# First loads of three stages issued one stage earlier in a hybrid decoder step

## The edit

The buffers and semaphores of the prompt's first two pairs, of six inputs of the latent stage and of the mixing stage's first tile are taken ahead of the stage before theirs. The projection's SyncE program issues the prompt's fifteen first loads behind the stores of its eighth tile, when those that they read have landed, and ahead of the stores of its ninth tile. The prompt's SyncE program begins with six latent loads. These get two semaphores of their own: one for the four page tables, on which the index arithmetic waits, and one for the query rows and their weights, on which the first matmuls wait; the other nine loads stay in the latent stage. The mixing stage's first two loads go behind the weight loads at the end of the window stage.

```diff
 def project(nc, t, ident):
...
                 load_angles(i * P + P)
+            for name in ("kr_t", "kn_t", "q_t", "v"):
+                sp.wait_ge(st[name], 16 * PROMPT_TILES)
+            t["pairs"].load_shared(sp)
+            for n in range(2):
+                t["pairs"].load_scored(sp, n)
+                t["pairs"].load_values(sp, n)
             store(TILES, (TILES - 1) * P)
...
 class PromptPairs:
-    def __init__(self, nc, t, sb, sem):
+    def __init__(self, nc, t, ctx):
...
-        self.bias = [[sb(f"bias{u}{h}", [P, SEQ]) for h in range(2)] for u in range(2)]
...
 def attend_prompt(nc, t, ident):
...
-        pairs = PromptPairs(nc, t, sb, sem)
+        pairs = t["pairs"]
+        pairs.bias = [[sb(f"bias{u}{h}", [P, SEQ]) for h in range(2)] for u in range(2)]
...
-                pairs.load_shared(sp)
-                for n in range(2):
-                    pairs.load_scored(sp, n)
-                    pairs.load_values(sp, n)
+                t["latent"].load(sp, t)
...
+class LatentInputs:
+    def __init__(self, nc, ctx):
...
+        self.row_pages, self.row_part = sb("row_pages", [P, CHUNKS * DEC_BATCH], I32), sb("row_part", [P, 1])
+        self.block_pages, self.block_part = sb("block_pages", [P, 4 * CHUNKS * DEC_BATCH], I32), sb("block_part", [P, 1])
+        self.q_nope, self.w_uk_blocks = sb("q_nope", [NOPE, HEADS, N_SAMPLE]), sb("w_uk_blocks", [NOPE, HEADS, BLOCKS - 1, P])
+        self.pages_known, self.q_in = nc.alloc_semaphore("lat_pages_known"), nc.alloc_semaphore("lat_q_in")
+
+    def load(self, sp, t):
+        for dst, name in ((self.block_pages, "block_pages"), (self.block_part, "c_block_part"), (self.row_pages, "page_rows"), (self.row_part, "c_page_part")):
+            sp.dma_start(dst[:, :], t[name]).then_inc(self.pages_known, 16)
+        sp.dma_start(self.q_nope[:, :, :], t["q_t"][:, 0:NOPE, SEQ:SEQ + N_SAMPLE].rearrange("h e n -> e h n")).then_inc(self.q_in, 16)
+        sp.dma_start(self.w_uk_blocks[:, :, :, :], t["w_uk_blocks"]).then_inc(self.q_in, 16)
...
 def attend_latent(nc, t, ident):
...
-        N_IN = 15
+        N_IN = 9
...
-                load(block_pages[:, :], t["block_pages"])
-                load(block_part[:, :], t["c_block_part"])
-                load(row_pages[:, :], t["page_rows"])
-                load(row_part[:, :], t["c_page_part"])
-                load(q_nope[:, :, :], t["q_t"][:, 0:NOPE, sample].rearrange("h e n -> e h n"))
-                load(w_uk_blocks[:, :, :, :], t["w_uk_blocks"])
...
-                pe.wait_ge(inputs_in, 16 * N_IN)
+                pe.wait_ge(q_in, 32)
                 for cb in range(BLOCKS - 1):
                     for h in range(HEADS):
...
                     last.then_inc(q_made, 1)
+                pe.wait_ge(inputs_in, 16 * N_IN)
...
-                dve.wait_ge(inputs_in, 16 * N_IN)
+                dve.wait_ge(pages_known, 16 * 4)
                 v_.tensor_scalar(block_index[:, :], block_pages[:, :], float(BLOCK_ROWS), block_part[:, 0:1], ALU.mult, ALU.add).then_inc(indexed, 1)
                 v_.tensor_scalar(row_index[:, :], row_pages[:, :], float(PAGE // TILES_CHUNK), row_part[:, 0:1], ALU.mult, ALU.add).then_inc(indexed, 1)
+                dve.wait_ge(inputs_in, 16 * N_IN)
...
 class MixWeights:
...
+        self.o, self.x = sb("o", [P, D_MODEL]), sb("x", [P, D_MODEL])
...
 def load_mix_weights(sp, t):
...
         sp.dma_start(dst, src).then_inc(m.loaded, 16)
+    sp.dma_start(m.o[:, :], t["o_cat"][0:P, :]).then_inc(m.o_in, 16)
+    sp.dma_start(m.x[:, :], t["x_all"][0:P, :]).then_inc(m.x_in, 16)
...
 def mix_and_route(nc, t, ident):
...
-                sp.dma_start(o[:, :], t["o_cat"][0:P, :]).then_inc(o_in, 16)
-                sp.dma_start(x[:, :], t["x_all"][0:P, :]).then_inc(x_in, 16)
...
 def program(nc, t, phases):
...
+            if phase is project:
+                latent_ctx = ctx.enter_context(ExitStack())
+                prompt_ctx = ctx.enter_context(ExitStack())
+                t["latent"], t["pairs"] = LatentInputs(nc, latent_ctx), PromptPairs(nc, t, prompt_ctx)
             t["phase_sems"] = []
             phase(nc, t, ident)
+            if phase is attend_prompt:
+                prompt_ctx.close()
+            if phase is attend_latent:
+                latent_ctx.close()
```

More of the change, by code:

```diff
@@ L436, with sb, sem @@
 class PromptPairs:
-    def __init__(self, nc, t, sb, sem):
+    def __init__(self, nc, t, ctx):
+        def sb(name, shape):
+            return ctx.enter_context(nc.sbuf_tensor(f"b_{name}", shape, F32))
+        def sem(name):
+            return nc.alloc_semaphore(f"b_{name}")
         self.t = t
@@ L738, with sb @@
 SLOTS = 3
+class LatentInputs:
+    def __init__(self, nc, ctx):
+        def sb(name, shape, dt=F32):
+            return ctx.enter_context(nc.sbuf_tensor(f"lat_{name}", shape, dt))
+        self.row_pages, self.row_part = sb("row_pages", [P, CHUNKS * DEC_BATCH], I32), sb("row_part", [P, 1])
[7 more added lines that the diff above has]
+        sp.dma_start(self.w_uk_blocks[:, :, :, :], t["w_uk_blocks"]).then_inc(self.q_in, 16)
 def attend_latent(nc, t, ident):
@@ L757, in attend_latent @@
         N = REQUEST_PAIRS * CHUNKS
-        row_pages, row_part = sb("row_pages", [P, CHUNKS * DEC_BATCH], I32), sb("row_part", [P, 1])
-        block_pages, block_part = sb("block_pages", [P, 4 * CHUNKS * DEC_BATCH], I32), sb("block_part", [P, 1])
+        given = t["latent"]
+        row_pages, row_part, block_pages, block_part = given.row_pages, given.row_part, given.block_pages, given.block_part
+        q_nope, w_uk_blocks = given.q_nope, given.w_uk_blocks
         row_index, block_index = sb("row_index", [P, CHUNKS * DEC_BATCH], I32), sb("block_index", [P, 4 * CHUNKS * DEC_BATCH], I32)
@@ L762, in attend_latent @@
         turned_pages = [[sb(f"turned_pages{s}{b}", [P, 4, BLOCKS, PAGE]) for b in range(2)] for s in range(SLOTS)]
-        q_nope, q_rope = sb("q_nope", [NOPE, HEADS, N_SAMPLE]), sb("q_rope", [P, HEADS, N_SAMPLE])
-        w_uk_blocks, w_uv = sb("w_uk_blocks", [NOPE, HEADS, BLOCKS - 1, P]), sb("w_uv", [P, 512])
+        q_rope, w_uv = sb("q_rope", [P, HEADS, N_SAMPLE]), sb("w_uv", [P, 512])
         q_blocks = sb("q_blocks", [P, DEC_BATCH, BLOCKS, HT])
@@ L779, in attend_latent @@
         sum_bank, misc = psum("sum_bank", 512), psum("misc", 512)
-        inputs_in, indexed = sem("inputs_in"), sem("indexed")
+        pages_known, q_in, inputs_in, indexed = given.pages_known, given.q_in, sem("inputs_in"), sem("indexed")
         pages_in, rows_in = [sem(f"pages_in{s}") for s in range(SLOTS)], [sem(f"rows_in{s}") for s in range(SLOTS)]
@@ L1086, in __init__ @@
         self.plan, self.earlier = sb("plan", [P, 1 + 4]), sb("earlier", [EXPERTS, P])
-        self.loaded = nc.alloc_semaphore("mix_weights_in")
+        self.o, self.x = sb("o", [P, D_MODEL]), sb("x", [P, D_MODEL])
+        self.loaded, self.o_in, self.x_in = (nc.alloc_semaphore(f"mix_{n}_in") for n in ("weights", "o", "x"))
 def load_mix_weights(sp, t):
@@ L1357, in mix_and_route @@
         ones = sb("ones", [P, P])
-        o, o_n, o_t = sb("o", [P, D_MODEL]), sb("o_n", [P, D_MODEL]), sb("o_t", [P, KC, P])
-        x, x_mid = sb("x", [P, D_MODEL]), sb("x_mid", [P, D_MODEL])
+        o, x, o_in, x_in = m.o, m.x, m.o_in, m.x_in
+        o_n, o_t = sb("o_n", [P, D_MODEL]), sb("o_t", [P, KC, P])
+        x_mid = sb("x_mid", [P, D_MODEL])
         h, h_t = sb("h", [P, D_MODEL]), sb("h_t", [P, KC, P])
@@ L1390, in mix_and_route @@
         rank_bank = ctx.enter_context(nc.psum_tensor("mix_rank_bank", [P, 512], F32))
-        o_in, x_in = sem("o_in"), sem("x_in")
         o_squared, o_root, o_normed, o_cleared = sem("o_squared"), sem("o_root"), sem("o_normed"), sem("o_cleared")
```

## The computation

```python
def layer(x, ...):                       # x: prompt rows, and sample rows with a past of 8192
    p = rmsnorm(x) @ w_in                # one projection; its columns go to two groups of heads
    q, c_kv, k_rope = latents(p)         # group A: low-rank q and kv latents, rotary key
    o_a = mla_prompt(...)                # group A, prompt: causal softmax, k and v made from the latents
    o_a = mla_sample(...)                # group A, sample: scores against the paged latent cache,
                                         #   past = pool[page_table]; q_lat = q_nope @ w_uk
    o_b = dilated_prompt(...)            # group B: three dilated windows with a distance penalty
    o_b = dilated_sample(...)            # group B, sample: against the last 2048 keys
    x = x + concat(rmsnorm(o_a), rmsnorm(o_b)) @ w_out
    return x + moe(rmsnorm(x))           # top 1 of 4 groups, then top 2 of 8 experts
```

## Where the time went without the edit

| | before |
|---|---|
| median of 3 runs | 1934.85 us (1934.57 to 1945.05) |
| profiled execution, its own time | 1937.88 us |
| its span in the profile | 1936.1 us |
| mean granted clock of TensorE | 0.911 |
| TensorE matmul busy | 1566.3 us (81%) |
| VectorE busy | 563.5 us (29%) |
| ScalarE busy | 419.4 us (22%) |
| GpSimd busy | 227.8 us (12%) |
| HBM, mean over the span | 299 GB/s |

### Its profile

The page is one execution under the profiler, slowest core; times in us unless marked ns, Lnnn a source line. Parts: engine busy times, 40 slices in busy tenths (PEclk is TensorE's granted clock), DMA queues, the critical chain, the costliest instruction groups (busy, mean ns, idle before and its releaser), DMA issues. The chain is left out here.

```text
span 1936.1 us, 28824 instructions
## 1 busy us (share of the span) xinstructions
PE 1566.3 (81%) x11257; PEld 774.3 (40%) x11257; DVE 563.5 (29%) x1698; ACT 419.4 (22%) x893; POOL 227.8 (12%) x280
## 2 busy tenths in 40 slices
PE   6699999599988768887556699839999999989640
PEld 3345445255544345555333355532333333322210
DVE  0222222266666412323222155530110011000016
ACT  1112112155555402222111134300100010000002
POOL 0001100000000056665000000000110010000000
PEclk9799999899999959999777899859999999999875
DMA  9598998432322089988399432278999999999738
GB/s 342 196 310 279 320 307 268 104 64 66 109 88 71 23 270 342 355 312 326 128 413 412 139 125 94 90 305 351 403 407 424 412 403 423 405 408 424 295 113 283
DMA packets 136677, 513.61 MB, mean 265 GB/s; under 512 B 24808, under 2 KB 65448, under 8 KB 106152
## 3 DMA queue, kind: packets, MB, share of 16 engines
q1 hardware_dynamic: 110664, 340.88, 46.9%
q0 software_dynamic: 23520, 166.48, 24.1%
q10 hardware_dynamic: 2384, 4.72, 0.7%
HBM read 462.91 MB, written 116.23 MB: 299 GB/s over the span
## 5 line engine op out<-in xcount | busy, mean ns | idle before, releaser
L405 PE MATMUL a_bank<-a_w_in,a_x_t 128*128 128x512 f32 (+1 forms) x576 | 232.7, 565 | 6.6 <-DVE a_x_t L337 5.9
L830 POOL DMA_INDIRECT lat_turned_pages<-cache_blocks,lat_block_index x128 | 121.3, 947 | 424.0 <-DVE lat_row_index L992 385.4
L1999 PE MATMUL ex_up_bank<-ex_matrix,ex_x_t 128*32 128x512 f32 x1376 | 156.0, 598 | 8.1 <-DMA ex_matrix<-w_up 8.1
L405 PEld LDWEIGHTS a_bank<-a_w_in,a_x_t 128*128 128x128 f32 x576 | 110.1, 192 | 124.0 <-issue 101.0
L1999 PE MATMUL ex_gate_bank<-ex_matrix,ex_x_t 128*32 128x512 f32 x1376 | 153.5, 595 | 0.0
L1517 PE MATMUL mix_bank<-mix_w_out,mix_o_t 128*128 128x512 f32 x288 | 127.6, 602 | 1.8 <-DVE mix_o_t L1694 1.0
L646 ACT ACTIVATE b_scores<-b_scores,b_low 128x256 f32<-128x256 f32 (+7 forms) x128 | 99.1, 775 | 127.2 <-DVE b_low L697 126.5
L891 PE MATMUL lat_sum_bank<-lat_rows,lat_probs_t 128*64 128x128 f32 x1024 | 72.4, 292 | 36.6 <-DVE lat_probs_t L1018 34.3
L598 PE MATMUL b_turn<-ident,b_scores 128*128 128x128 f32 x576 | 86.5, 280 | 15.5 <-ACT b_probs_t L655 10.9
L2024 PE MATMUL ex_gate_bank<-ex_matrix,ex_hidden_t 128*32 128x512 f32 x688 | 92.1, 595 | 2.8 <-DMA ex_matrix<-w_down 1.3
L2024 PE MATMUL ex_up_bank<-ex_matrix,ex_hidden_t 128*32 128x512 f32 x688 | 91.6, 592 | 0.0
(11 more groups left out here) (367 smaller groups left out, 1851.3 us busy)
## 6 DMA issues: line engine op xcount, KB each, us to landing
ex_matrix<-w_gate SPq DMA_DIRECT2D x62, 1024.0 KB, 9.2
ex_matrix<-w_up SPq DMA_DIRECT2D x62, 1024.0 KB, 12.1
ex_matrix<-w_down SPq DMA_DIRECT2D x62, 1024.0 KB, 12.4
sw_v_new<-state_sw_v POOLq DMA_DIRECT2D x32, 1020.0 KB, 15.3
sw_k_new<-state_sw_k POOLq DMA_DIRECT2D x32, 1020.0 KB, 17.9
win_k_t<-window_k_t SPq DMA_DIRECT2D x8, 2560.0 KB
win_v<-window_v SPq DMA_DIRECT2D x8, 2560.0 KB
com_y<-expert_rows SPq DMA_DIRECT2D x16, 512.0 KB, 6.7
```

Of the source, the lines that this page charges most:

```text
L405: last = mm(proj[n][:, 0:width], x_t[:, k, :], w_in[:, k, c0:c0 + width], start=(k == 0), stop=(k == KC - 1))
L830: gp.indirect_dma_start(out=turned_pages[s][b][:, d, :, :].rearrange("p a n -> p (a n)"), out_offset=None, in_=t["cache_blocks"], in_offse ...
L1999: last = mm(banks[p][strip(j), :], x_t[p][:, k, strip(j)], chunk(m, j, k, 0), start=(k == 0), stop=(k == KC - 1))
```

## On the chip

Change in run time: -0.99%.

| | before | after |
|---|---|---|
| median | 1935.66 us (1934.57 to 1945.05, 4 runs) | 1920.09 us (1917.01 to 1922.03, 4 runs) |
| ratio to before | | 0.9901 (95% interval 0.9873 to 0.9929) |
| profiled execution, its own time | 1937.88 us | 1922.03 us |
| its span in the profile | 1936.1 us | 1920.2 us |
| mean granted clock of TensorE | 0.911 | 0.917 |

By the medians the kernel is 15.6 us faster, by the ratio about 1.0% (0.7 to 1.3).

The account below looks back on a forecast made before the run. The prediction took idle waits for first loads at three stage starts as the removable time, the rest untouched: 5.7 + 13.2 + 1.5 = 20.4 us off 1934.85 us, so 1914.5 us, range 1907 to 1924.

Parts of the forecast that it names:

- the forecast of the starts: At three stage starts, idle waits for first loads shrink: prompt 5.7 us, latent about 13.2 us, mixing 1.5 us.
- the sum: Whole kernel: the three savings at stage starts, 5.7 + 13.2 + 1.5 = 20.4 us, or 1.05%.
- a stage starting earlier ends earlier by as much: All three stages: the rest of each is untouched, so the full 20.4 us at the starts comes off the kernel.
- the slower side of the forecast: Projection's end pushed out 14.7 us by prompt loads, latent gain given back: about 1942 us; slower by over 1% given 4%.

## Afterwards

### Why the forecast of the starts held and the sum was 4.8 us too large

The main cause of the measured 15.6 us is the latent stage's start. Before, one signal for fifteen loads held back 64 query matmuls, and the chain from these to the first scores takes 21.1 us in seven of the eight profiles. With the query rows and weights loaded one stage ahead, the time from the prompt stage's last store to the first query matmul fell from 16.8 to 3.3 us. With this part of the change alone the kernel took 1927.52 us beside 1938.07, 10.5 us less.

- *The latent stage: 13.2 us were forecast, because the query matmuls, and not the page gathers, set the first scores.* The size was 13.5 us, and the mechanism holds. With only the queries loaded early and the gathers starting 9.1 us behind them, the first scores still came 22.1 us behind the stage's start. With only the page tables early, they came at 51.1 us, 16.5 us later than before the change. The forecast that the other nine loads land under the query matmuls held too (10.0 of 13.9 us). It did not see that this depends on the query loads, a weight load of 1 MB among them, having gone ahead: with these back in the stage beside running gathers, the last load took 20.4 us from issue to consumer instead of 5.8.
- *The prompt stage: 5.7 of 14.7 us were forecast, because VectorE's zero fills stay and end only 6 us before the loads used to land.* It was 5.9 us, and the fills end the wait as forecast. That the size came so close is in part luck: in two other profiles of kernels that load in the stage the loads landed so that the gain would have been 6.0 and 3.8 us. With the fills moved into the projection as well, the first matmul follows the barrier at once, 8.7 us sooner. The kernel then took 1915.33 us, ratio 0.985 (0.981 to 0.989) to before, but by the medians only 4.8 us less than with the fills in the stage.
- *The sizes of these two.* The rows give 690.20 - 676.75 = 13.45 us and 387.63 - 381.66 = 5.97 us. The forecast took about 0.3 us off each without a reason; the 13.5 and 5.9 us of the runs lie nearer to the plain differences.
- *The projection was forecast to end as before.* Its last tile does take the 36.2 us of before. The loads put off that tile's early stores by up to 12 us, and the queue has caught up before the last ones. So the slower side of the forecast, in which the loads push out the projection's end, did not come.
- *The mixing stage: 1.5 us were forecast, because SyncE is still issuing weight loads.* It was 1.6 us, and 1.6 with this part alone, which no time can show (ratio 1.0, 0.9978 to 1.0021).
- *The step that failed: "a stage starting earlier ends earlier by as much".* The starts came to 21.0 us, but the rest of the kernel does not keep its length. In the pair of profiles the experts stage is 3.6 us longer (564.6 to 568.2), the last sum 2.4, the mixing stage behind its first square 1.1 and the projection 1.7, and the latent stage from its first scores on is 3.5 us shorter, 5.1 us more in all. The latent piece goes with the granted clock: over four kernels with the same work in it, 233.6 to 243.2 us go with a mean clock of 0.96 to 0.91, whatever part of the change they have; why the clock differs is open. The projection's 1.7 us are there at the first tile's last store (77.4 to 79.1 us), long before the first load that moved (337.8 us), and with the zero fills moved it ends at 367.8 us as before. The experts stage is not explained by even scatter: about 564.7 us in the three kernels without any of the latent part, about 568 in the five with it, of which 1.7 us are one fall of the clock to half behind a wait no longer than that in the kernel before. That the longer experts stage goes with the latent part is shown; its cause is open.

With only the page tables early, GpSimd's gathers and SyncE's loads passed in equal numbers of packets, but not of bytes: from 681 to 691 us 718 packets of gathers with 3.56 MB and 719 of loads with 0.18 MB. The Trainium skill, "DMA: Bandwidth & Descriptors", section "Issuing engines are not separate DMA queues", states that transfers issued by the scalar, sync or gpsimd engine run on the same 16 DMA engines and interleave. By that, the gathers and the loads share one supply, and the trace agrees with those counts.

In the experts stage the granted clock behind the wait was 0.50 and then 1.00 of full speed, and 0.65 in a 2 us slice of the profile that holds some of both. The Trainium skill, "TensorE: Matmul & The Clock Gate", Part 1, has TensorE's clock at two levels, 1.2 and 2.4 GHz. The traces agree: no other share than 0.50 and 1.00 stands in them there.

### What to carry to other kernels

When a load is moved ahead of a stage, look for what the stage's first instruction would wait for next: here a run of zero fills kept 8.7 of 14.7 us, and a queue still busy with weights kept 2 of 3.6. Give each consumer a signal of its own, and load what feeds the longest chain first: starting the stage's heavy traffic earlier without the queries made the first scores come 16.5 us later than in the kernel before. A forecast of the time needs room for the stretches that the change does not touch; in this kernel a change of 1% needs several profiles, compared piece by piece, as stretches with the same work differed by up to 9.6 us.

### What the runs showed of the hardware that was not expected

- With only the page tables early, SyncE's small loads got as many packets through as the indirect gathers beside them, but few bytes: 719 packets with 0.18 MB beside 718 with 3.56 MB in 10 us, and the last input load of the latent stage took 20.4 us instead of 5.5. With the query loads gone ahead it took 5.8 beside the gathers, of which 348 packets passed beside 1576 of loads in 9 us.
- The same 2600 matmuls stood in stretches of 233.6 to 243.2 us with a mean granted clock of 0.96 to 0.91, in kernels whose programs are the same there.
- Behind waits of 2.04 to 3.54 us TensorE's clock fell to half in five kernels, and 72 matmuls took 12.20 us; behind waits of 2.06 to 2.46 us at the same place in three others it did not, and they took 10.50.
- SyncE took 7.76 us to issue one small store behind fifteen loads, where 0.35 us is usual.
